# A decoder step with three mixers: query tiles first, and the end of one GDN head under the solve of the next

## The diff under test

Four query tiles become tiles 0 to 3 and the SSD tiles follow. The first two tiles' `post` is now a product with the norm into the place of the queries, without a convolution; the history's sums leave the end of the first stage for the stretch of the next two tiles. In GDN the last z tile of a head's group moves behind the three GDN tiles of the next head. A head's steps 0 to 19 are spread over all its tiles, with a given number of slots for each, and steps 20 to 29 of the head before stand among them (step 20 behind step 4, ... step 28 behind step 12, step 29 behind step 15). For that, `g_r1`, `g_kend`, `g_attn` and `g_qg` have a second buffer, and the PSUM banks are dealt out anew: the scan and the turning use side bank 0, the solve banks 1 and 3, the outputs stay in bank 2.

```diff
-TILES = ssd_tiles(0, EARLY_SSD)
-TILES += [("qm", i, COL_QM + P * i) for i in range(MEM_H)]
+TILES = [("qm", i, COL_QM + P * i) for i in range(MEM_H)]
+TILES += ssd_tiles(0, EARLY_SSD)
...
-    TILES += z_tiles(Z_AFTER[_h - 1] if _h else 0, Z_AFTER[_h])
-    if _h + 1 < GDN_H:
-        TILES += gdn_tiles(_h + 1)
+    _z = z_tiles(Z_AFTER[_h - 1] if _h else 0, Z_AFTER[_h])
+    TILES += _z[:-1] + (gdn_tiles(_h + 1) if _h + 1 < GDN_H else []) + _z[-1:]
...
+STEP_SLOTS = {0: 5, 1: 4, 2: 4, 17: 4, 19: 2}
+SCAN_AFTER = {4: 20, 5: 21, 6: 22, 7: 23, 8: 24, 9: 25, 10: 26, 11: 27, 12: 28, 15: 29}
...
-        items += [("xn", k)] + [("xunit", 6)] * (k == 5) + [("xunit", 7)] * (k == 7) + [("proj", 2, k), ("proj", 3, k)]
-    items += [("xend",)]
-    for n in range(2):
-        items += [("post", n, s) for s in range(1, 7)]
-    items += [("post", 2, s) for s in range(6)]
+        items += [("xn", k)] + [("xunit", 6)] * (k == 5) + [("xunit", 7)] * (k == 7) + [("proj", 2, k)] + [("proj", 3, k - 1)] * (k > 0)
+    items += [("xend",), ("post", 2, 0), ("proj", 3, KT - 1)]
...
-        after = []
+        steps = []
         for s in range(CARRY):
-            after += [("gdn", h, s)] + extra.get(s, [])
-        items += spread(main[:FIRST], before) + spread(main[FIRST:], paced(after))
+            beside = extra.get(s, [])
+            if h and s in SCAN_AFTER:
+                beside = beside + [("gdn", h - 1, SCAN_AFTER[s])]
+            steps += [("gdn", h, s)] + [PAUSE] * (STEP_SLOTS.get(s, 3) - 1 - len(beside)) + beside
+        lead = FIRST if h == 0 else 0
+        items += spread(main[:lead], before) + spread(main[lead:], steps)
...
-    g_r1, g_r2, g_kend, g_natf, g_attn, g_qg, g_e1, g_e2, g_tf, g_res, g_ttf, g_wt = (
-        r_side.place(f"g_{n}", [P, NC, P]) for n in "r1 r2 kend natf attn qg e1 e2 tf res ttf wt".split())
+    g_r1_0, g_r2, g_kend_0, g_natf, g_attn_0, g_qg_0, g_e1, g_e2, g_r1_1, g_kend_1, g_attn_1, g_ttf, g_wt = (
+        r_side.place(f"g_{n}", [P, NC, P]) for n in "r1_0 r2 kend_0 natf attn_0 qg_0 e1 e2 r1_1 kend_1 attn_1 ttf wt".split())
...
-                    V.tensor_tensor(halves(conv_u[:, buf(n), :]), proj_ps(n), halves(x_rstd[:, :]), ALU.mult).then_inc(sem("first_read"), 1)
+                    V.tensor_tensor(halves(y_raw[:, 16 + i, :]), proj_ps(n), halves(x_rstd[:, :]), ALU.mult)
+                    V.tensor_tensor(dec[:, NCONV + i, :], proj_ps(n)[:, 0, 0:DB], x_rstd[:, 0:DB], ALU.mult).then_inc(sem("first_read"), 1)
```

More of the change, by code:

```diff
@@ L144 @@
                   ("e_tot_done", 1), ("w_end_exp", 1)],
-    "setup_dve": [("eps_set", 3), ("wsm_split", 2), ("ident_r", 1), ("hist_step", 5), ("small_copied", 1), ("sp_abs", 1),
+    "setup_dve": [("eps_set", 3), ("wsm_split", 2), ("ident_r", 1), ("small_copied", 1), ("sp_abs", 1), ("hist_step", 5),
                   ("sp_done", 1), ("da_done", 1), ("cum_copied", 2), ("w_end_diff", 1), ("row0", 2),
@@ L153 @@
     "gdn_pe": [("g_turned", 1), ("g_rows", 1), ("g_gram", 1), ("g_t0_ps", 1), ("g_tf_ps", 1), ("g_res_ps", 1),
-               ("g_fix_ps", 1), ("g_wt_ps", 1), ("g_y_turned", 1)],
+               ("g_fix_ps", 1), ("g_wt_ps", 1)],
     "gdn_act": [("g_sq", 8), ("g_ln", 1), ("g_ea", 1), ("g_ke", 1), ("g_qrow", 1), ("g_exp", 2),
-                ("g_tf", 1), ("g_wt", 1), ("g_vcopy", 4), ("g_ysq", 1),
-                ("g_y_copied", 1)],
+                ("g_tf", 1), ("g_wt", 1)],
+    "gdn_scan_act": [("g_vcopy", 4), ("g_ysq", 1), ("g_y_copied", 1)],
     "gdn_dve": [("g_rowx", 1), ("g_row", 1), ("g_col", 1), ("g_colt", 1), ("g_scaled", 3), ("g_sub", 2),
-                ("g_qg", 1), ("g_nat", 1), ("g_attn", 1), ("g_tt0", 1), ("g_resx", 1), ("g_res", 1), ("g_ttf", 1),
-                ("g_state", 4), ("g_y_ss", 1), ("g_ms", 1), ("g_y_scaled", 1)],
+                ("g_qg", 1), ("g_nat", 1), ("g_attn", 1), ("g_tt0", 1), ("g_resx", 1), ("g_res", 1), ("g_ttf", 1)],
+    "gdn_scan_dve": [("g_state", 4), ("g_y_ss", 1), ("g_ms", 1), ("g_y_scaled", 1)],
     "att_pe": [("a_scores", 1), ("a_turned", 1), ("a_y_ps", 1)],
@@ L217, in timeline @@
     for k in range(KT):
[L218 to L222 removed]
+        items += [("xn", k)] + [("xunit", 6)] * (k == 5) + [("xunit", 7)] * (k == 7) + [("proj", 2, k)] + [("proj", 3, k - 1)] * (k > 0)
+    items += [("xend",), ("post", 2, 0), ("proj", 3, KT - 1)]
     msq = [("msq", k) for k in range(KT)]
     mh = [("mh", k) for k in range(KT)]
[L226 to L227 removed]
+    early = [("smallturn",), PAUSE, PAUSE, ("smallpost",), PAUSE, PAUSE, ("hist",), ("smallpost2",)] + msq[:3] + [PAUSE, PAUSE, ("smallexp",)] + msq[3:6]
+    early += [("smallcum",)] + msq[6:9] + [("smallend",)] + msq[9:] + [PAUSE, ("mrstd",)] + mh[:2] + [PAUSE, ("mcol",)] + mh[2:6]
     items += spread(proj_items(EARLY_SSD, T_MEM), early)
@@ L263, in timeline @@
         a, b = 2 * h - 2, 2 * h - 1
+        before = []
         if h == 0:
             before = [("decssd0", 0)] + [PAUSE] * 3 + [("decssd0", 1)] + [PAUSE] * 4 + [("decssd0", 2)] + [PAUSE] * 3 + [("decssd0", 3)]
[L266 to L272, removed]
         extra = {}
@@ L276, in timeline @@
                 extra[s] = [("decssdy", (a, b)[n // 2 % 2], n % 2 + n // 4 * 2)]
+            extra[0] = [("decssd", a)]
+            extra[4] += [("decssd", b)]
             extra[9] += [("decssdw", a)]
@@ L483, in build, with g_qg @@
     g_e_at = (r_side.next + 6 * NC * P * 4, r_side.next + 7 * NC * P * 4)
-    g_r1, g_r2, g_kend, g_natf, g_attn, g_qg, g_e1, g_e2, g_tf, g_res, g_ttf, g_wt = (
-        r_side.place(f"g_{n}", [P, NC, P]) for n in "r1 r2 kend natf attn qg e1 e2 tf res ttf wt".split())
+    g_r1_0, g_r2, g_kend_0, g_natf, g_attn_0, g_qg_0, g_e1, g_e2, g_r1_1, g_kend_1, g_attn_1, g_ttf, g_wt = (
+        r_side.place(f"g_{n}", [P, NC, P]) for n in "r1_0 r2 kend_0 natf attn_0 qg_0 e1 e2 r1_1 kend_1 attn_1 ttf wt".split())
+    p_at = r_side.next + 2 * NC * P * 4
     g_t, g_tt, g_p = (r_side.place(f"g_{n}", [P, NC, P], F32R) for n in "t tt p".split())
+    g_r1, g_kend, g_attn = (g_r1_0, g_r1_1), (g_kend_0, g_kend_1), (g_attn_0, g_attn_1)
+    g_tf = at("g_tf", [P, NC, P], F32, g_e_at[1])
+    g_res = at("g_res", [P, NC, P], F32, p_at)
+    def g_qg(h):
+        return y_raw[:, h, DB:NT].rearrange("p (c t) -> p c t", c=NC) if h % 2 else g_qg_0
     g_natm = [at(f"g_natm{i}", [P, NC, P], F32R, e_start) for i, e_start in enumerate(g_e_at)]
@@ L801, in ssd_turn_y, with mem_squares @@
             last.then_inc(sem("s_y_turned"), 1)
+        def mem_squares(kk):
+            pe.wait_ge(*upto("m_sq", kk + 1))
+            mm(side[1][:, 0:MEM_T], ones, m_sq[:, kk % 2, :], start=kk == 0, stop=kk == KT - 1).then_inc(sem("m_sq_used"), 1)
         for it in items:
@@ L817, in _ @@
             elif k == "msq":
-                kk = it[1]
-                if kk == 0:
+                if it[1] == 0:
                     pe.wait_ge(*upto("small_copied", 1))
-                pe.wait_ge(*upto("m_sq", kk + 1))
-                mm(side[1][:, 0:MEM_T], ones, m_sq[:, kk % 2, :], start=kk == 0, stop=kk == KT - 1).then_inc(sem("m_sq_used"), 1)
+                else:
+                    mem_squares(it[1] - 1)
+            elif k == "mrstd":
+                mem_squares(KT - 1)
             elif k == "kv":
@@ L950, in _ @@
                     else:
-                        pe.wait_ge(*upto("g_y_copied", h))
-                        pe.wait_ge(*upto("g_vcopy", 4 * h))
-                        pe.wait_ge(*upto("g_y_scaled", h))
+                        pe.wait_ge(*upto("g_ttf", h))
+                        if h >= 2:
+                            pe.wait_ge(*upto("g_y_copied", h - 1))
                     for c in range(NC):
@@ L963, in _ @@
                     pe.wait_ge(*upto("g_row", h + 1))
+                    if h:
+                        pe.wait_ge(*upto("g_wt", h))
                     for i in range(2):
@@ L1004, in _ @@
                             for c in range(NC):
-                                last = one(quad(side[2])[:, c, :], g_tt[:, c, :], g_p[:, c, :])
+                                last = one(quad(side[1])[:, c, :], g_tt[:, c, :], g_p[:, c, :])
                         last.then_inc(sem("g_tat"), 1)
@@ L1011, in _ @@
                     for c in range(NC):
-                        last = turn(quad(side[0])[:, c, :], g_tt[:, c, :].bitcast(F32), ident)
+                        last = turn(quad(side[1])[:, c, :], g_tt[:, c, :].bitcast(F32), ident)
                     last.then_inc(sem("g_tf_ps"), 1)
@@ L1017, in _ @@
                     for c in range(NC):
-                        last = one(quad(side[1])[:, c, :], g_natf[:, c, :], g_tf[:, c, :])
+                        last = one(quad(side[3])[:, c, :], g_natf[:, c, :], g_tf[:, c, :])
                     last.then_inc(sem("g_res_ps"), 1)
@@ L1022, in _ @@
                     for c in range(NC):
-                        last = one(quad(side[2])[:, c, :], g_res[:, c, :], g_tt[:, c, :].bitcast(F32))
```

(100 more changed lines are left out.)

## The computation

```python
h = rmsnorm(x, norm_w)
proj = jnp.einsum('bld,de->ble', h, w_in)
xbc_in, dt_raw, qkv_in, b_raw, a_raw, q_mem, z = jnp.split(proj, splits, axis=-1)
xbc, ssd_conv_new = causal_conv(ssd_conv_prev, xbc_in, ssd_conv_w, ssd_conv_b)
qkv, gdn_conv_new = causal_conv(gdn_conv_prev, qkv_in, gdn_conv_w, None)
...
T = lax.linalg.triangular_solve(eye + Amat, ..., left_side=True, lower=True, unit_diagonal=True)
u = jnp.einsum('bnhij,bnhjv->bnhiv', T, vc * bc[..., None])
wk = jnp.einsum('bnhij,bnhjk->bnhik', T, kb * jnp.exp(Gc)[..., None])
...
def step(S, inp):                       # the scan of a GDN head over its chunks
    u_c, w_c, qg_c, a_c, ke_c, gl_c = inp
    v_new = u_c - jnp.einsum('bhik,bhkv->bhiv', w_c, S)
    o = jnp.einsum('bhik,bhkv->bhiv', qg_c, S) + jnp.einsum('bhij,bhjv->bhiv', a_c, v_new)
    S = S * jnp.exp(gl_c)[..., None, None] + jnp.einsum('bhjk,bhjv->bhkv', ke_c, v_new)
    return S, o
...
y = jnp.concatenate([headnorm(y_ssd), headnorm(y_gdn), headnorm(y_mem)], axis=-1)
y = y * mix_norm_w * silu(z)
return x + einsum('ble,ed->bld', y, w_out), ...
```

## Where the time went without the edit

| what | value |
|---|---|
| median of three runs | 1459.7 us |
| the profiled execution | 1456.87 us, span 1455.1 us |
| TensorE (PE) busy | 1342.8 us, 92% of the span |
| VectorE (DVE), ScalarE (ACT), GpSimd (POOL) busy | 52%, 43%, 29% |
| mean granted clock of TensorE | 0.975 |
| share of TensorE in the chain that ended last | 73% (VectorE 13%, ScalarE 7%) |
| granted clock from 76 to 88 us | 0.55, then 0.50 |
| granted clock from 760 to 775 us | 0.77 |
| VectorE, one g_p of a doubling level (128x512) | 688 ns, 48 of them |

### Its profile

How to read it: one execution, slowest core, us unless ns; L and a number is a source line. 1 busy time by engine, 2 the same in 40 slices (tenths; PEclk the granted TensorE clock), 3 DMA queues, 4 the chain that set the end, 5 groups by cost and what they waited for, 6 DMA issues and landing times.

```text
span 1455.1 us, 26137 instructions
## 1 busy us (share of the span) xinstructions
PE 1342.8 (92%) x10599; PEld 1292.3 (89%) x10599; DVE 762.6 (52%) x1315; ACT 622.1 (43%) x1245; POOL 418.9 (29%) x426
## 2 busy tenths in 40 slices
PE   7979999799999899898989999999999899998995
PEld 7969989779888899898888989999999899997995
DVE  7854444420566343555646382534354667665554
ACT  7555446432443343434333434334342553344553
POOL 0000010002344354534453452636340311211112
PEclk9989999999999999999999999999999999998998
DMA  7223552153111123231413222212222276765653
GB/s 279 81 70 109 157 177 66 52 161 115 44 59 45 59 59 117 61 104 59 145 56 96 71 88 61 73 54 68 85 60 59 77 246 218 234 214 192 185 179 101
DMA packets 48407, 161.27 MB, mean 111 GB/s; under 512 B 5296, under 2 KB 10832, under 8 KB 48032
## 3 DMA queue, kind: packets, MB, share of 16 engines
q1 hardware_dynamic: 39344, 130.77, 29.3%
q10 hardware_dynamic: 8832, 28.33, 5.7%
q0 software_dynamic: 112, 0.50, 0.1%
HBM read 144.32 MB, written 15.26 MB: 110 GB/s over the span
## 4 chain that ended last, share of the span: by engine, by line
PE 73%; DVE 13%; ACT 7%; issue 4%; POOL 1%; DMA 1%; ACTq 0%; SPq 0%; DVEq 0%; POOLq 0%
PE ps L880 36%; PE ps L1182 15%; PE ps L778 11%; DVE s_st L1976 2%; DVE conv_a L1782 2%; PE ps L837 2%; PE ps L841 2%; PE ps L1150 1%; PE ps L1132 1%; ACT g_e L1415 1%; DVE fin L2083 1%; ACT w_hi L1212 1%; DVE conv_a L1659 1%; PE ps L1039 1%; DVE g_p L1898 1%
## 5 line engine op out<-in xcount | busy, mean ns | idle before, releaser
L880 PE MATMUL ps<-h_hi,w_hi 128*128 128x260 f32 x1856 | 411.9, 304 | 28.4 <-ACT conv_a L1342 9.1
L880 PE MATMUL ps<-h_lo,w_hi 128*128 128x260 f32 x1856 | 378.9, 286 | 0.0
L880 PE MATMUL ps<-h_hi,w_lo 128*128 128x260 f32 x1856 | 378.7, 286 | 0.0
L1212 ACT ACTIVATE w_hi<-w_raw 128x512 fp32r<-128x512 f32 x424 | 256.2, 624 | 285.6 <-PE ps L880 138.0
L880 PEld LDWEIGHTS ps<-h_hi,w_hi 128*128 128x128 f32 x1856 | 294.0, 194 | 41.4 <-issue 34.8
L2095 POOL TENSOR_TENSOR w_lo<-w_raw,w_hi 128x512 fp32r<-128x512 f32 x156 | 208.5, 1343 | 312.2 <-ACT w_hi L1212 312.2
L880 PEld LDWEIGHTS ps<-h_lo,w_hi 128*128 128x128 f32 x1856 | 292.5, 193 | 0.0
L880 PEld LDWEIGHTS ps<-h_hi,w_lo 128*128 128x128 f32 x1856 | 292.1, 192 | 0.0
L1620 DVE TENSOR_TENSOR w_lo<-w_raw,w_hi 128x512 fp32r<-128x512 f32 x268 | 185.7, 715 | 151.4 <-ACT w_hi L1212 149.8
L1182 PE MATMUL ps<-y_hi,w_hi 128*128 128x260 f32 x640 | 185.5, 290 | 10.0 <-DVE w_lo L1620 4.3
L1182 PE MATMUL ps<-y_lo,w_hi 128*128 128x260 f32 x640 | 183.6, 287 | 0.0
(11 more groups left out here) (365 smaller groups left out, 1951.5 us busy)
## 6 DMA issues: line engine op xcount, KB each, us to landing
w_raw<-in_w_in SPq DMA_DIRECT2D x120, 512.0 KB, 3.6
w_raw<-in_w_out SPq DMA_DIRECT2D x80, 512.0 KB, 3.7
w_raw<-in_w_mem SPq DMA_DIRECT2D x16, 512.0 KB, 3.6
x_t<-in_x_t SPq DMA_DIRECT2D x8, 520.0 KB, 9.5
fin<-in_x_t SPq DMA_DIRECT2D x8, 520.0 KB, 6.2
out_y_t<-fin SPq DMA_DIRECT2D x16, 260.0 KB, 2.5
c_kv<-in_c_k ACTq DMA_DIRECT2D x8, 512.0 KB, 4.9
c_kv<-in_c_v ACTq DMA_DIRECT2D x8, 512.0 KB, 4.1
```

The source lines that it names most:

```text
L880: last = mm(out[:, hf, :], w, a[:, kk, HALF * hf:HALF * hf + HALF], start=(kk == 0 and j == 0), stop=(kk == KT - 1 and j == 2))
L1212: A(w_hi_of(g)[:, s], raw[:, g % NRAW, s], ACT.Copy).then_inc(sem("w_hi_done"), 1)
```

## Expected

TensorE, busy for 92% of the span, was taken to bound the kernel; 10 us at the start plus 15 and 5 us in GDN made 30 us off 1459.7 us, about 1428 us, range 1412 to 1445 us.

## On the chip

Run time went down by 1.7%.

The changed kernel takes 1435.24 us (median of four runs, 1433.7 to 1437.78) against 1459.62 us for the kernel before on the same chip: a ratio of 0.9834, 95% interval 0.9813 to 0.9855, so 24.4 us less.

What follows compares the result with a forecast made beforehand.

Steps and rivals of the forecast that it cites:

- The start: First tiles: query tiles need no convolution, so TensorE's 9.13 us wait and the clock drop go; net about 10 us.
- 2 us of new waits: First tiles: allowance of 2 us for convolutions now running beside the small projections and the memory split.
- low clock behind the stop: From 82 to about 89 us, TensorE at clock 0.50 passes 20 matmuls in 4 us against 28, losing some 3 us.
- GDN: Seven heads and head 0: about three projection blocks behind each solve step remove waits; 15 us plus 5 us.
- two thirds of 23.1 us of waits: GDN, seven heads: of 20.5 us solve-chain and 2.6 us scan-state waits on TensorE, 15 us go.
- 5 us from smaller things: GDN: 5 us more from head 0, the smaller waits and a clock dip near 765 us.
- 1 us a head for the old head's norm: GDN: old head's norm stays in VectorE's queue ahead of a copy the solve needs, an estimated 1 us a head.
- The way to the other side: GDN: old head's norm and state updates hold VectorE, six levels of 1 us, seven heads, 42 us; 1471 us; slower 0.05.
- The clock dips: Whole kernel: clock dips should be fewer, taking the time a little beyond the summed gain; no separate size.

## Looking back

### Why the prediction was right, and where a term was mis-sized

The prediction said 1428 us, range 1412 to 1445, and 24.4 us were won where it had 30. Both mechanisms that it named acted; of its terms one was sized well and the other came out at about half, because new waits arose that it had no term for.

**The start (forecast 10 us).** The step: query tiles need no convolution, so TensorE's stop of 9.13 us behind ScalarE and VectorE goes, the clock no longer falls, and 2 us of new waits come. The trace shows GDN beginning 12.3 us earlier; the query tiles alone, on the old kernel, gave 9.3 us by the medians (1459.17 to 1449.84 us). The stop is gone, the clock stays at 1.00 from 76 to 88 us where it was at 0.50 to 0.55, and one new stop of 2.4 us came at 105 us. What ended that one the profile doesn't say. This step held. One size in it was loose: for the low clock behind the stop it took 3 us, but 20 matmuls in 4 us instead of 28 lose 2 us in the 7 us from 82 to 89 us.

**GDN (forecast 20 us: two thirds of 23.1 us of waits, 5 us from smaller things).** The step: with three projection blocks behind each step of the solve, VectorE's operations fit into the gaps. That mechanism held: between 620 and 1140 us (600 to 1125 us in the new kernel) the waits for VectorE's results in the doubling levels (g_p, g_t) and for the scan's state went from 14.9 us to 1.2 us, and when the same steps were drawn together again those for g_p and g_t came back with 21.9 us and the kernel took 1479.8 us. It did not act on the other 8.2 of the 23.1 us: g_row, which follows step 0's logarithm, went from 5.6 to 4.9 us, and g_natm, GpSimd's product with a mask, rose from 2.6 to 6.0 us. So 11.0 us of these waits went, where 15 were forecast. And the phase became only 8.2 us shorter in the trace (643.1 to 634.9 us); the GDN part alone gave 12.2 us by the medians. The failing term is what was to remain: the prediction took the waits that it could see and reduced them, and allowed for no new one but an estimated 1 us a head for the old head's norm in VectorE's queue. No wait of TensorE in the new trace is put down to that norm. In its place came 15.7 us in seven stops for weights, one per head. Over the whole phase 24.5 us of old waits went and 21.6 us came, in new stops and longer ones.

**The main cause of what was measured.** The gain is two removals: the 9.13 us stop at the start with the low clock behind it, and the short waits of the solve and the scan. The loss of about half of the GDN gain has one main cause: moving the z tile to the end of its group put its SiLU between the logarithm and exponentials of the next head's step 0 and the weight split in ScalarE's in-order queue. Each of seven heads then pays two more table loads of 1.28 us. One of them and the SiLU itself stand ahead of the weights' high part (w_hi), which starts 2.00 us instead of 0.10 us behind the start of the last exponential. GpSimd makes the low part (w_lo) from it, and TensorE stops for that for 1.7 to 3.2 us a head. With only that SiLU moved ahead of step 0 the kernel took 1421.8 us instead of 1435.2, the waits for w_lo fell from 15.7 to 3.0 us and the table loads from 80 to 66. In the trace of that kernel, an execution of 1417.5 us, the GDN phase lasts 618.5 us, 24.6 us less than before: what the forecast gave GDN, and more, was there and was handed back.

The Trainium skill, "ScalarE activation tables: per-element evaluation and per-set limits", section "What a function is on this engine", says that two functions in different sets are one table load of 1283 ns apart; the trace agrees, every load in it is 1283 ns. The Trainium skill, "ScalarE: Activation LUTs", section "What ACT_TABLE_LOAD costs", adds a drain of about 1380 ns to each switch. Here the activation starts 0.01 to 0.02 us after its load has ended (load 564.45 to 565.73 us, activation at 565.74), and the next load 0.02 us after that activation (ended at 566.04, load at 566.06), so the measurement decides: 1.28 us for a switch in this queue.

**The way to the other side (1471 us).** It had VectorE held up by the old head's norm and state before every doubling level. This did not happen: g_t has one wait of 0.6 us in the whole phase and g_p two of 0.6 us. That g_p and g_t can wait again is shown by the kernel whose steps were drawn together, but there through the missing distance.

**The clock dips, of which the forecast expected fewer.** The one near 765 us is gone: from 760 to 775 us the clock is 1.00, where it was 0.77. But a new one stands behind the stop of 3.20 us at 870 us, as the windows of the kernel after show:

```profile
760.00:775.00 15.00, 15.00 (x128) 1.00 0.32 107
870.00:875.00 5.00, 5.00 (x30) 0.66 0.37 107
```

In the two profiled executions the dips moved with the stops and did not become fewer: GDN has three stretches at the lower clock before and six after, and the mean granted clock of the execution is 0.975 in both. The other three executions of the new kernel show 0.979 to 0.981 against 0.972 to 0.976 in eight of the kernel before, so over the runs the clock rose by about half a hundredth.

### What to carry to other kernels

Where every engine walks one list in order, moving an item changes what stands around it in each engine's queue: before moving a tile's end, look at which activation function it brings and which functions its new neighbours use, because a foreign function between two others buys two table loads and delays whatever stands behind. When long waits of one chain are spread away, ask which supply (here the splitting of weights over ScalarE and GpSimd) ran in their shadow and will end last next: with the steps drawn together the same table loads gave no stop for weights, while TensorE stood for the solve. A wait named after one engine should be followed through that engine's own wait: GpSimd stood idle for 8.74 us here, and the cause was in ScalarE's list.

### What was not expected of the hardware

A stop costs more than its length. When the z tile's SiLU was moved ahead of step 0, TensorE's idle time in GDN fell from 40.0 to 28.2 us and its busy time for the same tiles from 594.9 to 590.3 us: 11.8 us less of idle time made the phase 16.4 us shorter. When the steps were drawn together the idle time rose to 55.1 us and the busy time to 625.0 us, at a mean clock of 0.94 instead of 0.98: 15.1 and 30.1 us, which make up the 45.2 us by which that phase grew.

The lower clock accounts for this busy time. Summed over windows of 1 us (length times one minus the granted clock), it takes 10.3 us in GDN of the kernel after, 5.2 us with the SiLU moved and 39.7 us with the steps drawn together. Without that share TensorE is busy for about 585 us in all three, though TensorE's waits in GDN number 25, 22 and 37. In the kernel before it is 593 us (599.9 less 6.8), with the query tiles alone 593 us too, with the GDN part alone 585 us. So some 8 us of busy time went with the new GDN order, and not with the number of stops; where they come from the runs do not show.

The same stop does not always bring the lower clock. Of four stops of 2.0 us for g_natm in the kernel after, two have a stretch of 4 to 5 us at the lower level behind them (the clock is 0.72 from 579 to 585 us and 0.76 from 653 to 660 us) and two have none (1.00 from 727 to 735 us and from 801 to 809 us).
